# Scores of the stick-breaking and neighbourhood heads as three passes of rounded operands

### What does this kernel compute?

```python
# stick-breaking attention: a query sees the keys before it
z = jnp.einsum("bhqd,bhkd->bhqk", qb.astype(jnp.float32), k32) * scale
log_beta = jax.nn.log_sigmoid(z)
log_1m = jnp.where(mask, jax.nn.log_sigmoid(-z), 0.0)
suffix = lax.cumsum(log_1m, axis=3, reverse=True) - log_1m
wts = jnp.where(mask, jnp.exp(log_beta + suffix), 0.0)
...
# neighbourhood attention: a query sees a window of rows and columns of the token grid
s = jnp.einsum('bqhd,bikhd->bhqik', qblk, kblk).astype(jnp.float32) * scale + bias
s = jnp.where(colmask[:, None, :], s, -jnp.inf)
p = jax.nn.softmax(s.reshape(B, H, GRID_W, kr * GRID_W), axis=-1)
```

### What does the change do?

A pair's queries and keys are rounded by ScalarE to high parts (`pair_hi`), and VectorE takes the rests (`pair_lo`); the four tiles lie in rows 8 to 11 of `Yh` and `Yl`, which hold nothing at that time. A score is then three accumulated passes of such operands in place of one float32 product. In each block the first narrow head and one wide head take turns pass by pass, then the other wide head and the second narrow head; the second narrow head starts after the first has ended, as before. The window and global heads keep their float32 scores. Steps are counted by other semaphores (`nb_ok` for the narrow step, `t_s` for the wide one), and the waits of ScalarE, VectorE and GpSimd on them are moved accordingly; those lines are left out below.

```diff
@@ -203,6 +203,8 @@
         Pb = part(4096, 4, S)
+        Qh, Ql, Kh, Kl = Yh[:, 8:10, :], Yl[:, 8:10, :], Yh[:, 10:12, :], Yl[:, 10:12, :]
+        pair_rows = {"q": (QT, Qh, Ql), "k": (KT, Kh, Kl), "qn": (QT, Qh, Ql), "kn": (KT, Kh, Kl)}
         PT = part(6144, 2, 4 * S)
...
@@ -580,18 +585,38 @@
                     wait(pe, t_e, g)
-                def head(t, h, c0, c1):
+                def head(t, h, c0, c1, part=None):
+
                     b, lo, hi = block_of(kind, t), 64 * h, 64 * h + 64
-                    k0 = key_chunks(kind, b)[0] * P
-                    keys = {GQA: KT[lo:hi, grp, c0:c1], WIN: KT2[lo:hi, grp, c0:c1]}.get(kind, KT[lo:hi, par, c0:c1])
-                    return pe.matmul(pair_bank(kind, t)[:, h, c0 - k0:c1 - k0], queries[lo:hi, b * P:(b + 1) * P], keys,
-                                     start=True, stop=True)
+                    k0, q = key_chunks(kind, b)[0] * P, slice(b * P, (b + 1) * P)
+                    out = pair_bank(kind, t)[:, h, c0 - k0:c1 - k0]
+                    if part is None:
+                        keys = {GQA: KT, WIN: KT2}[kind][lo:hi, grp, c0:c1]
+                        return pe.matmul(out, queries[lo:hi, q], keys, start=True, stop=True)
+                    rows, keys = ((Qh, Kh), (Ql, Kh), (Qh, Kl))[part]
+                    return pe.matmul(out, rows[lo:hi, par, q], keys[lo:hi, par, c0:c1], start=(part == 0), stop=(part == 2))
                 def span(t):
                     cs = key_chunks(kind, block_of(kind, t))
                     return cs[0] * P, (cs[-1] + 1) * P
                 k0, k1 = span(t)
+                if kind in (STICK, NBR):
+                    for part in range(3):
+                        mm = head(t + 1, 0, *span(t + 1), part)
+                        if part == 2:
+                            mm.then_inc(nb_ok, 1)
+                        mm = head(t, 1, k0, k1, part)
+                    mm.then_inc(t_s, 2)
+                    for part in range(3):
+                        mm = head(t, 0, k0, k1, part)
+                        if part == 2:
+                            mm.then_inc(t_s, 2)
+                        if part == 0:
+                            pe.wait_ge(nb_ok, narrow)
+                        mm = head(t + 1, 1, *span(t + 1), part)
+                    mm.then_inc(nb_ok, 1)
+                    return
                 cuts = (k0, k0 + 256, k1) if k1 - k0 == S else (k0, k1)
...
@@ -599,10 +624,10 @@
                         if c1 == k1:
-                            mm.then_inc(t_s, 1)
+                            mm.then_inc(t_s, 1 if kind == GQA else 2)
                 if kind != GQA:
                     pe.wait_ge(nb_ok, narrow)
-                    head(t + 1, 1, *span(t + 1)).then_inc(t_s, 2)
+                    head(t + 1, 1, *span(t + 1)).then_inc(nb_ok, 1)
             def turn(kind, g, t):
...
@@ -769,10 +794,10 @@
                         if t == 0:
-                            pe.wait_ge(taken, nu * i + (tb + 2))
+                            pe.wait_ge(qk_lo, 2 * i + (2 if kind == STICK else 18))
                         if t % 2 == 0:
                             scores(kind, g, par, t, first=first and t == 0,
-                                   narrow=2 * i + (t // 2 + (1 if kind == STICK else 25)))
+                                   narrow=4 * i + (2 * (t // 2) + (1 if kind == STICK else 49)))
                         pumped(2 * t)
...
@@ -1065,11 +1090,14 @@
                 out_proj(f"down{layer}b", norm)
-            def exps(kind, g, t, i=0):
+            def exps(kind, g, t, i=0, narrow=None):
                 w = P * len(key_chunks(kind, block_of(kind, t)))
                 if kind == STICK:
-                    act.wait_ge(t_s, g + 2)
+                    if t % 2:
+                        act.wait_ge(nb_ok, narrow)
+                    else:
+                        act.wait_ge(t_s, g + 4)
                     wait(act, t_p, g - 2)
...
@@ -1244,6 +1272,11 @@
                     act.activation(sg[:, :], gx[:, :], ACT.Tanh).then_inc(th_ok, 1)
+            def pair_hi(tag, t, par):
+                act.wait_ge(taken, t)
+                src, hi, _ = pair_rows[tag]
+                act.activation(hi[:, par, :], src[:, par, :], ACT.Copy).then_inc(qk_hi, 1)
+
             def square_head(r):
...
@@ -1258,11 +1291,16 @@
                 split(ub + 3, 1, KD)
+                pair_hi(tags[0], tb + 1, 0)
+                pair_hi(tags[1], tb + 2, 0)
                 def pair(i, par, first, last):
                     n_pump = (0 if kind == STICK else 1) if last else nu
                     def pumped(j):
+                        for q in range(0 if last else 2):
+                            if (8 * q + 7) // nu + 1 == j:
+                                pair_hi(tags[q], nu * i + (tb + 3 + q + 1), 1 - par)
                         if last and kind == STICK and j == 1:
...
@@ -1842,9 +1883,15 @@
                     dve.tensor_tensor(raw[par], bank, rt[:, :], ALU.mult).then_inc(taken, 1)
+            def pair_lo(tag, n, par):
+                dve.wait_ge(qk_hi, n)
+                src, hi, lo = pair_rows[tag]
+                dve.tensor_tensor(lo[:, par, :], src[:, par, :], hi[:, par, :].bitcast(F32), ALU.subtract).then_inc(qk_lo, 1)
+
             def pairs8(seg, kind, name, nu, y0, tags):
                 g0, o0, ub, tb = STEP0[seg], OUT0[seg], UNIT0[name], TAKEN0[name]
                 norm = "mix1" if kind == STICK else "odd"
+                lo0 = 0 if kind == STICK else 16
                 inverse_root(norm)
...
@@ -1853,12 +1900,17 @@
                 split(ub + 3, 1, KD)
+                pair_lo(tags[0], lo0 + 1, 0)
+                pair_lo(tags[1], lo0 + 2, 0)
                 take(tags[2], ub + 2, 0)
                 def pair(i, par, first, last):
                     n_pump = (0 if kind == STICK else 1) if last else nu
                     def pumped(j):
+                        for q in range(0 if last else 2):
+                            if (8 * q + 7) // nu + 2 == j:
+                                pair_lo(tags[q], 2 * i + (lo0 + 3 + q), 1 - par)
                         if last and kind == STICK and j == 0:
```

More of the change, by code:

```diff
@@ L282, in program @@
         t_av = sem("t_av")
+        qk_hi, qk_lo = sem("qk_hi"), sem("qk_lo")
         v_tp, v_ok = sem("v_tp"), sem("v_ok")
@@ L413, in load_mem @@
                 pool.wait_ge(t_s, STEP0[seg])
+                if seg == "mem1":
+                    pool.wait_ge(nb_ok, 80)
                 pool.wait_ge(v_ok, n_v)
@@ L945, in _ @@
                         scores(kind, g, i % 2, t, (i % 4) // 2, first=i % 4 == 0 and t == 0, queries=ring[i % 4],
-                               narrow=2 * (i - 4) + t // 2 + 17)
+                               narrow=4 * (i - 4) + 2 * (t // 2) + 33)
                     pump(2 * t, 2, ub + first, tb + first, first % 2)
@@ L1278, in pair @@
                         g = 8 * i + (g0 + 2 * t)
-                        exps(kind, g, t)
+                        exps(kind, g, t, narrow=4 * i + (2 * (t // 2) + 2))
                         pumped(2 * t)
@@ L1542, in ffn, with before_exp @@
                 out_proj(f"down{layer}b", nrm)
-            def before_exp(kind, g, t, i=0, par=0, between=None):
+            def before_exp(kind, g, t, i=0, par=0, between=None, narrow=None):
                 b = block_of(kind, t)
@@ L1567, in before_exp @@
                     return
-                dve.wait_ge(t_s, g + 2)
+                if kind != GQA and t % 2:
+                    dve.wait_ge(nb_ok, narrow)
+                else:
+                    dve.wait_ge(t_s, g + (2 if kind == GQA else 4))
                 if kind == GQA:
@@ L1879, in pair @@
                             first_low = lambda: split(nu * i + (ub + 4), 1 - (nu * par + 3) % 2, KD)
-                        before_exp(kind, g, t, 0, par, first_low)
+                        before_exp(kind, g, t, 0, par, first_low, 4 * i + (2 * (t // 2) + 50))
                         pumped(2 * t)
@@ L2046, in _ @@
                         expand(i + 2)
-                    before_exp(kind, g, t, i - 4)
+                    before_exp(kind, g, t, i - 4, narrow=4 * (i - 4) + 2 * (t // 2) + 34)
                     if i == 0 and t == 0:
```

### What does the profiler show before the change?

One profiled execution on the slowest core, in us unless ns is written; L12 is line 12 of the kernel. 1 busy time (PEld: TensorE's weight loads), 2 busy tenths in 40 slices (PEclk: granted clock), 3 DMA queues, 4 the chain that ended last, 5 costly groups with the idle time before them and its releaser, 6 DMA issues.

```text
span 1916.1 us, 25428 instructions
## 1 busy us (share of the span) xinstructions
PE 1893.5 (99%) x9090; PEld 1512.7 (79%) x9090; DVE 1068.7 (56%) x1711; ACT 786.9 (41%) x1256; POOL 163.5 (9%) x241
## 2 busy tenths in 40 slices
PE   9999999999999999999999999999999999999997
PEld 7888888888888777688888888866677887777776
DVE  7787534434456667644343446476666555555553
ACT  6576422222234444532312234355554343444442
POOL 3111000000000000000000000000002053531000
PEclk9999999999999999999999999999999999999998
DMA  7323232323322122222322232111313232322221
GB/s 250 113 94 121 99 96 91 114 83 99 101 96 77 56 66 66 79 90 97 109 99 88 92 108 85 67 45 61 94 56 93 81 94 80 90 76 92 74 97 61
DMA packets 49854, 173.83 MB, mean 91 GB/s; under 512 B 7472, under 2 KB 9648, under 8 KB 49776
## 3 DMA queue, kind: packets, MB, share of 16 engines
q1 hardware_dynamic: 43312, 162.62, 25.4%
q0 software_dynamic: 6464, 10.19, 2.2%
HBM read 168.58 MB, written 4.21 MB: 90 GB/s over the span
## 4 chain that ended last, share of the span: by engine, by line
PE 94%; DVE 2%; ACT 2%; issue 1%; DMA 1%; DVEq 0%; SPq 0%; ACTq 0%
PE ps L477 17%; PE ps L479 17%; PE ps L478 17%; PE sc L477 5%; PE sc L479 5%; PE sc L478 5%; PE tr L479 4%; PE tr L477 4%; PE tr L478 4%; PE ps L647 3%; PE tr L613 3%; PE sc L587 2%; PE ps L587 2%; PE sc L618 1%; PE ps L634 1%
## 5 line engine op out<-in xcount | busy, mean ns | idle before, releaser
L994 ACT ACTIVATE Wh<-Wr 128x1024 fp32r<-128x1024 f32 (+2 forms) x268 | 300.3, 1121 | 648.3 <-PE ps L479 294.7
L477 PE MATMUL ps<-Hh,Wh 128*128 128x512 f32 x1136 | 465.8, 410 | 0.0
L479 PE MATMUL ps<-Hh,Wl 128*128 128x512 f32 x1136 | 444.3, 391 | 0.0
L478 PE MATMUL ps<-Hl,Wh 128*128 128x512 f32 x1136 | 443.2, 390 | 0.0
L1427 DVE TENSOR_TENSOR Wl<-Wr,Wh 128x1024 fp32r<-128x1024 f32 (+2 forms) x268 | 352.4, 1315 | 132.4 <-ACT Wh L994 131.1
L477 PEld LDWEIGHTS ps<-Hh,Wh 128*128 128x128 f32 x1136 | 213.5, 188 | 56.3 <-issue 16.4
L479 PEld LDWEIGHTS ps<-Hh,Wl 128*128 128x128 f32 x1136 | 213.2, 188 | 46.9
L478 PEld LDWEIGHTS ps<-Hl,Wh 128*128 128x128 f32 x1136 | 213.9, 188 | 39.4 <-issue 0.5
L477 PE MATMUL sc<-Hh,Wh 128*128 128x512 f32 x432 | 168.9, 391 | 0.0
L479 PE MATMUL sc<-Hh,Wl 128*128 128x512 f32 x432 | 168.2, 389 | 0.0
L478 PE MATMUL sc<-Hl,Wh 128*128 128x512 f32 x432 | 168.1, 389 | 0.0
(11 more groups left out here) (289 smaller groups left out, 2556.8 us busy)
## 6 DMA issues: line engine op xcount, KB each, us to landing
Wr<-in_w SPq DMA_DIRECT2D x228, 512.0 KB, 3.5
Wr<-in_w SPq DMA_DIRECT2D x32, 768.0 KB, 4.4
Wr<-in_w SPq DMA_DIRECT2D x16, 640.0 KB, 3.9
scr<-in_rpb POOLq DMA_DIRECT2D x128, 24.0 KB, 2.2
X<-in_x SPq DMA_DIRECT2D x8, 256.0 KB, 3.9
Wr<-in_wri SPq DMA_DIRECT2D x4, 512.0 KB, 3.4
out_t<-X SPq DMA_DIRECT2D x8, 256.0 KB, 2.3
scr<-d_rel POOLq DMA_DIRECT2D x8, 192.0 KB, 3.8
```

Source lines behind the costliest of these rows:

```text
L477: pe.matmul(bank[:, 0:n], hi, rh[:, k, :], start=(k == 0), stop=False)
L478: pe.matmul(bank[:, 0:n], hi, rl[:, k, :], start=False, stop=False)
L479: return pe.matmul(bank[:, 0:n], lo, rh[:, k, :], start=False, stop=(k == kc - 1))
L994: act.activation(place(Wh, slot, kc), place(Wr, slot, kc), ACT.Copy).then_inc(w_hi, 1)
```

### How long did it take before?

| what | value |
|---|---|
| time, median of 3 runs | 1917.92 us (1917.85 to 1918.55) |
| the profiled execution: its own time, its span | 1917.82 us, 1916.1 us |
| TensorE busy | 1893.5 us, 99% of the span |
| VectorE busy | 1068.7 us, 56% |
| ScalarE busy | 786.9 us, 41% |
| TensorE on the chain that ended last | 94% of the span |
| granted TensorE clock, mean | 0.997 of full speed |

### Did it help?

The edit cost 0.84% of the run time.

The changed kernel takes 1934.24 us (median, 1933.59 to 1934.37), beside 1918.08 us for the kernel before on the same chip: a ratio of 1.0084, with a 95% interval of 1.0071 to 1.0096. It is 16.2 us slower.

The account below looks back on a forecast made before the run. TensorE, busy 99% of the span, was taken as the bound. Neighbourhood blocks were to save 5.6 us and stick blocks 4.8, 10.4 in all, with 0.5 allowed for added work: 1907 us, between 1899 and 1919.

Parts of the forecast that it names:

- the added work on ScalarE and VectorE: For each pair, two roundings and two subtractions of about 0.7 us each; 0.5 us allowed in all.
- a pair's keys are ready well before its first score: Reason given, besides ScalarE 41% and VectorE 56% busy, for allowing the added roundings and subtractions only 0.5 us in all.
- The blocks of scores themselves: Score blocks on TensorE: 0.35 us off each of 16 neighbourhood blocks, 0.3 off 16 stick blocks on average, 10.4 us.
- The mechanism: In score blocks, heads side by side in the array's row halves, three passes each: 0.97 us wide stick, 0.81 neighbourhood.
- what a block takes beside streaming: In score blocks, uneven halves, the second narrow head's mid-block wait and some start-up keep streaming times unreached; no separate size.
- the forecast's sum: Streaming of a neighbourhood block with halves side by side: 3 x (384 + 256) columns a head, 0.81 us.
- TensorE sets the time: TensorE is busy 99% of the span, so what a block occupies there is paid almost in full.
- The strongest rival: Score passes don't overlap between row halves: neighbourhood 1.61 us, wide stick 1.94, kernel about 1925 us; slower given 0.16.

### Why was the prediction wrong?

**The main cause.** The change is slower because TensorE stands still at six of the eight stick pairs, 2.3 us each and 13.9 us in all, until VectorE has taken the rest of the pair's keys; and because the granted clock fell to its lower level behind three of these waits, which cost about 5.8 us more (pairs of 28.5, 30.0 and 28.5 us against 27.1 with the clock held). With nothing but the keys' rounding and rest moved earlier in the engines' programs for the stick pairs, all waits for them were gone, the clock held, and the time was 1916.02 us instead of 1934.24. With the roundings and the wait left in and the scores float32 again, it was 1932.94 us. Both ways round, it is the wait.

**The step that failed.** The forecast priced the added work on ScalarE and VectorE at 0.5 us, since both engines are about half idle and "a pair's keys are ready well before its first score". The first half was right, and it was the wrong thing to look at. The keys themselves are ready: VectorE writes them at 642.9 us, for scores due at 646.4. But the rounded keys go through the programs of two more engines, and the trace shows each of them taking its operations in program order. ScalarE rounds them behind a weight rounding and two sigmoids, at 645.1; VectorE takes the rest behind a weight rest, the mixed row's rest, a mask, two scans and a product, from 647.97 to 648.65. All this could be read from the diff (the rest is put two pump steps after the keys, in the last of the eight in which a pair's work is interleaved with the next projections) and from VectorE's timeline before the change. A busy share of 56% says nothing of where in the queue an operation stands. In a neighbourhood pair the keys' rest comes in the sixth of the eight pump steps and not in the last, and no such wait showed.

**The term that was mis-sized.** The blocks of scores themselves (both heads of a wide step and of the narrow step after it) were to give 10.4 us, 0.35 off each neighbourhood block and 0.3 off each stick block. They gave 0.22 us on the 16 neighbourhood blocks (1.44 to 1.22), 0.03 on the 8 wide stick blocks (1.49 to 1.46), and the 8 smaller stick blocks became longer by 0.16 (1.07 to 1.23): 3.5 + 0.2 - 1.3 = 2.4 us. The mechanism was right: the two heads do run side by side, and three short passes stream less than a float32 product. The Trainium skill says the same of small contractions: "TensorE: Matmul & The Clock Gate", Part 3, places them in different tiles of the array, where several matmuls run concurrently, and the trace agrees, with two heads starting at 648.79 together. At 384 columns the passes of a split head start 0.17 us apart, three of them 0.51, and the two matmuls of a float32 head 0.42 apart, which at that pace is 0.84. What was sized too small is what a block takes beside streaming. Measured as the forecast did, from the last pass ahead to the second one behind less two passes, a neighbourhood block went from 1.67 to 1.45 us; 0.81 of that is streaming by the forecast's sum, which left 0.51 us for everything else where it took 0.64. The rows show two such costs. In a block with 384 columns the second narrow head starts 0.67 to 0.68 us in, with narrow heads of 256 columns and of 128 alike; and after a start or a stop the first pass of 256 columns is followed by the next one in 0.22 us and not in 0.12. With the mid-block wait for the first narrow head put one pass later, on top of the earlier keys, the kernel took 1914.09 us: the stick blocks gave 0.11 and 0.08 us each back, the neighbourhood blocks nothing, and the second narrow head started no earlier. So its start doesn't go by the first narrow head's width; whether it goes by the wait or by the wide head ahead of it in the same half of the rows stays open. Of the 0.22 us, 0.06 is not the split's either: with float32 scores and the new counting of steps a neighbourhood block took 1.38 us. Which of the changed counts does that stays open.

**The sum.** The waits and the low clock cost 13.9 + 5.8 us and the split blocks gave 2.4; with 0.06 us on each of 8 window blocks that is 16.8 us, beside 16.2 measured.

**What held.** TensorE sets the time, and what a block gives up is gained: with the neighbourhood scores alone split the kernel took 1914.22 us, 0.9981 of the kernel before, and that stretch was 3.2 us shorter. The strongest rival, passes that don't overlap between the halves of the array, did not come true: a neighbourhood block would have needed 1.61 us of streaming alone and took 1.22. The time on the slower side had another cause, one that was not among the rivals.

### What carries over to other kernels?

When an operand gets one more step before its consumer, trace it through the program order of each engine that now touches it, to the time at which the consumer reaches its wait; idle shares don't answer that. In a stream that TensorE fills to 99%, a late operand cost its full delay here (a pair with the clock held grew by 2.45 us, with a wait of 2.3), and three times in six the clock as well. And price a block of a few short passes by the intervals between its starts, with its own waits in it, not by the columns that it streams: here the split and its new counting paid 0.22 us a block where the widths were 384 and 256, and lost 0.16 where they were 384 and 128.

### What did the runs show of the hardware that was not expected?

A stop of 2.3 us in an otherwise full stream was followed by a lower granted clock in some cases and not in others. In the changed kernel three of six such stops were followed by products 0.42 to 0.43 us apart instead of 0.23, at 1.4 to 2.9 us each; with float32 scores and stops of the same length it was one of six. Over whole executions the mean granted clock was 0.994 in all four of the changed kernel and 0.995 to 0.997 in the four with float32 scores, so the difference is not that of two single traces. What tells one stop from another, these traces don't show. The Trainium skill's "TensorE: Matmul & The Clock Gate", Part 1, calls the low clock the default state that activity releases, and names two states, 1.2 and 2.4 GHz. The two distances seen here, 0.43 and 0.23 us for the same pass, agree with the two.

The window blocks (384 and 256 columns, 8 of them), whose products the change doesn't touch, also went from 1.44 to 1.38 us wherever the steps are counted in the new way, in the changed kernel and in all four variants. This was not looked for and has no explanation here.
